# Decay segments of a state-space scan made by ScalarE in place of VectorE, with the copy of the turned states moved behind them

## The edit

VectorE's `segments` goes away. ScalarE makes the segments with the positive part of (bias minus PSUM), one bias column for each head and tile, which is the negative of what VectorE wrote; the exponential then takes them with a scale of minus one. ScalarE works on the segments of a pair ahead of `read_heads`, and copies the first half of the turned states behind `exponent` instead of ahead of `read_heads`.

```diff
--- before.py
+++ after.py
@@ -1741,9 +1741,19 @@
             silu(CG - 1)
             read_rows(0, 1)
 
+            def segments(j):
+
+                act.wait_ge(S["head_psum"], j + 1)
+                if j:
+                    act.wait_ge(S["exp_ready"], j)
+                for hh in range(2):
+                    for c in range(3):
+                        h = c * H + 2 * j + hh
+                        i = fn(seg[:, hh, tok(c)], bank[3 + hh][:, tok(c)], ACT.Relu, scale=-1.0, bias=tm[:, 1, h:h + 1])
+                i.then_inc(S["seg_ready"], 1)
+
             def read_heads(j):
 
-                act.wait_ge(S["seg_ready"], j + 1)
                 if j >= 2:
                     act.wait_ge(S["sn_ready"], 2 * j - 2)
                     act.wait_ge(S["off_read"], j - 1)
@@ -1785,7 +1795,7 @@
                 act.wait_ge(S["seg_ready"], j + 1)
                 if j:
                     act.wait_ge(S["yd_psum"], j)
-                fn(dec, seg, ACT.Exp).then_inc(S["exp_ready"], 1)
+                fn(dec, seg, ACT.Exp, scale=-1.0).then_inc(S["exp_ready"], 1)
 
             def store_states(j):
 
@@ -1842,9 +1852,10 @@
                 if j:
                     read_beside(late)
                     convolved += [n for kind, n in (late,) if kind == "conv"]
-                read_state(j, 0)
+                segments(j)
                 read_heads(j)
                 exponent(j)
+                read_state(j, 0)
                 if jj == 0:
                     read_b(j // 4)
                 read_state(j, 1)
@@ -2296,18 +2307,6 @@
                 dve.tensor_tensor(cbm[0:NS, SEQ:T], bank[7][0:NS, SEQ:T], causal[0:NS, SEQ:T], ALU.mult
                                   ).then_inc(S["cb_ready"], 1)
 
-            def segments(j):
-
-                dve.wait_ge(S["head_psum"], j + 1)
-                if j:
-                    dve.wait_ge(S["exp_ready"], j)
-                for hh in range(2):
-                    for c in range(3):
-                        h = c * H + 2 * j + hh
-                        i = dve.tensor_scalar(seg[:, hh, tok(c)], bank[3 + hh][:, tok(c)], tm[:, 1, h:h + 1],
-                                              0.0, ALU.subtract, ALU.min)
-                i.then_inc(S["seg_ready"], 1)
-
             def sample_states(j, half):
 
                 p = j % 2
@@ -2364,7 +2363,6 @@
             weigh(0)
             for j in range(PAIRS):
                 tiles, late = beside(j), beside(j - 1)[-1] if j else None
-                segments(j)
                 if j:
                     gated(j - 1)
                     use(late)
```

## The computation

```python
a_cum = jnp.cumsum(a.reshape(bsz, nc, q, SSD_HEADS), axis=2)
seg = a_cum[:, :, :, None, :] - a_cum[:, :, None, :, :]
decay = jnp.exp(jnp.where(causal, seg, -jnp.inf)).reshape(bsz, nc, q, q, G, R)
cb = jnp.einsum('bclgn,bcsgn->bclsg', cc, bc)
y_diag = jnp.einsum('bclgsr,bcsgrp->bclgrp', cb[..., None] * decay, xdt)
```

## Baseline

| what | value |
|---|---|
| median of 3 runs | 1535.34 us (1534.7 to 1537.41) |
| the profiled execution | 1537.08 us, span 1535.2 us |
| PE busy | 1424.8 us (93%) |
| DVE busy | 602.3 us (39%) |
| ACT busy | 381.1 us (25%) |
| POOL busy | 202.4 us (13%) |
| granted TensorE clock, mean | 0.981 |

### Its profile

One profiled execution on the slowest core, in us unless ns is written; L12 is line 12 of the kernel. 1 busy time (PEld: TensorE's weight loads), 2 busy tenths in 40 slices (PEclk: granted clock), 3 DMA queues, 4 the chain that ended last, 5 costly groups with the idle time before them and its releaser, 6 DMA issues.

```text
span 1535.2 us, 22060 instructions
## 1 busy us (share of the span) xinstructions
PE 1424.8 (93%) x8519; PEld 830.7 (54%) x8520; DVE 602.3 (39%) x1348; ACT 381.1 (25%) x642; POOL 202.4 (13%) x303
## 2 busy tenths in 40 slices
PE   5999999999999999989999899987999989999996
PEld 4988788788999544434434434432434434434432
DVE  4796888967544152312212212202212113112213
ACT  4556676756332141001001001000000001001002
POOL 4023444335930000000000000000000000000000
PEclk9999999999999999999999999998999999999999
DMA  7443554555444879999999999997999999999996
GB/s 225 147 136 112 145 166 124 170 154 158 148 155 151 328 290 387 427 428 429 427 429 428 429 428 429 428 427 290 406 429 428 429 428 429 428 429 429 429 422 238
DMA packets 127406, 495.85 MB, mean 323 GB/s; under 512 B 7300, under 2 KB 95420, under 8 KB 102200
## 3 DMA queue, kind: packets, MB, share of 16 engines
q1 hardware_dynamic: 89152, 471.75, 76.0%
q10 hardware_dynamic: 35888, 18.88, 4.2%
q0 software_dynamic: 2304, 4.40, 1.0%
HBM read 483.65 MB, written 11.34 MB: 322 GB/s over the span
## 4 chain that ended last, share of the span: by engine, by line
PE 60%; DMA 25%; DVE 8%; issue 3%; SPq 2%; ACT 1%; POOL 1%; DVEq 0%; ACTq 0%; POOLq 0%
DMA ring_b<-in_w_gu 23%; PE bank L1405 18%; PE bank L1488 9%; PE bank L1227 7%; PE bank L1342 3%; PE bank L900 3%; PE bank L909 3%; PE bank L881 3%; PE bank L1243 2%; PE bank L905 2%; PE bank L902 1%; DVE ring_r L2086 1%; SPq L583 1%; DVE arena L2222 1%; DVE arena L2224 1%
## 5 line engine op out<-in xcount | busy, mean ns | idle before, releaser
L1405 PE MATMUL bank<-ring_b,xe 128*64 128x512 f32 x1248 | 346.2, 618 | 36.6 <-DMA ring_b<-in_w_gu 36.5
L1405 PEld LDWEIGHTS bank<-ring_b,xe 128*64 128x64 f32 x1248 | 113.9, 142 | 253.3 <-issue 252.6
L1405 PE MATMUL bank<-ring,xe 128*64 128x512 f32 x768 | 226.0, 594 | 5.0 <-DMA ring<-in_w_gu 4.7
L1488 PE MATMUL bank<-ring,actT 128*64 128x512 f32 x720 | 213.0, 596 | 0.0
L1608 ACT ACTIVATE swi<-swi 128x256 f32<-128x256 f32 x66 | 27.3, 416 | 560.5 <-DVE swi L2535 528.1
L2535 DVE TENSOR_SCALAR swi<-bank 128x256 f32<-128x256 f32 x60 | 25.5, 425 | 314.5 <-PE bank L1405 309.7
L1227 PE MATMUL bank<-rounded,ring_r 128*128 128x320 f32 x912 | 133.7, 308 | 1.7 <-DVE ring_r L2362 1.7
L1227 PEld LDWEIGHTS bank<-rounded,ring_r 128*128 128x128 f32 x912 | 132.8, 188 | 2.6 <-DVE ring_r L2362 2.4
L853 POOL TENSOR_TENSOR kept<-take 128x256 bf16<-128x256 bf16 x15 | 9.2, 612 | 855.2 <-PE bank L1470 855.2
L1405 PEld LDWEIGHTS bank<-ring,xe 128*64 128x64 f32 x768 | 74.6, 137 | 76.4 <-issue 76.4
L1488 PE MATMUL bank<-ring_b,actT 128*64 128x512 f32 x240 | 105.8, 593 | 4.3 <-ACT actT L1970 4.3
(11 more groups left out here) (371 smaller groups left out, 2016.4 us busy)
## 6 DMA issues: line engine op xcount, KB each, us to landing
ring_b<-in_w_gu SPq DMA_DIRECT2D x79, 2048.0 KB, 16.5
ring<-in_w_gu SPq DMA_DIRECT2D x49, 2048.0 KB, 16.7
ring<-in_w_down SPq DMA_DIRECT2D x47, 2048.0 KB, 18.7
ring<-in_w_in SPq DMA_DIRECT2D x32, 1024.0 KB, 5.4
ring_b<-in_w_down SPq DMA_DIRECT2D x15, 2048.0 KB, 14.4
arena<-in_state_ssm ACTq DMA_DIRECT2D x16, 512.0 KB, 4.7
out<-arena ACTq DMA_DIRECT2D x16, 512.0 KB, 3.6
ring<-in_w_branch_ssd SPq DMA_DIRECT2D x8, 1024.0 KB, 5.2
```

What stands on the lines that cost most here:

```text
L1405: mm = pe.matmul(bank[q][side(h), :], xe[:, j, side(h)], moe_slot(2 * i + h, first)[:, 2 * FF * k + 512 * q:2 * FF * k + 512 * q + 512], s ...
L1488: mm = pe.matmul(bank[4 + half][side(h), :], actT[:, f, side(h)], w[:, D * k + 512 * half:D * k + 512 * half + 512], start=False, stop=(f ...
```

## A guess before measuring

The prediction took TensorE as nearly always busy in the loop over 16 head pairs, VectorE next. About 12 us lost against 5 to 9 us given back made 1540 us, range 1529 to 1551.

## Timing with the edit

Change in run time: +1.6%.

The changed kernel takes 1561.16 us (median of 4 runs, 1558.61 to 1562.83) against 1535.4 us before (4 runs): slower by 1.62%, ratio 1.0162 with a 95% interval of 1.0148 to 1.0177. The forecast was 1540 us with a range to 1551, so the direction came true and the size did not: 25.8 us in place of 5.

A forecast was written before the change was run, and what follows sets the result against it.

The forecast's parts named there:

- The mechanism: Pair loop: ScalarE's segments, table load, exponentials and copy stand in one line; TensorE's second turn waits about 2.2 us.
- One reading: Before the change, ScalarE copied the first turned states (0.59 us) in the time in which VectorE made the segments.
- The positive part needs no table of its own: ScalarE's segments in the pair loop: assumed to need no table load of their own.
- three of the eight pairs would hide the wait behind VectorE's work: Pairs with two projection tiles: three wait wholly (6.6 us), two at 1.7 us, three hide it behind VectorE's work.
- the openings of a group: Four openings of a group in the pair loop add 0.5 us of loss each.
- what VectorE gives back: Pair loop: taking the segments off VectorE gives back 5 to 9 us.
- VectorE's segments were on the chain: In the two pairs shown, VectorE's six segment operations stand on the chain with 1.42 and 1.51 us.
- The outcome in which TensorE's stall falls into time that it lost anyway: Pair loop: the stall falls into time already lost to VectorE and 9 us come through, giving about 1527 us.

## Looking back

### Why the prediction had the direction right and the size wrong

**The main cause.** The change has two parts that pull apart. Segments on ScalarE are a gain: with the copy of the turned states left ahead of them (below: the kernel with the copy first) the kernel took 1525.26 us, 10.9 us less than the 1536.11 us that the kernel before took beside it. The copy behind segments, table load and both exponentials is the loss: the only difference between that kernel and the changed one is the place of the copy, and it costs 35.9 us (1561.16 less 1525.26). In the loop over the pairs this is 35.0 us: 22.0 us more in which TensorE stands, waiting for that copy, and 13.0 us more busy time for the same matmuls at a lower granted clock (0.96 against 1.00).

**The mechanism was right.** The prediction said that ScalarE's work would stand in one line, 1.28 us table, 1.6 us segments, 0.66 and 0.74 us exponentials, 0.59 us copy, and that TensorE's second turn of the sample states would wait about 2.2 us for the copy. The changed kernel shows that line: the six positive parts 1.56 us (220.05 to 221.61), table 1.28, exponentials 0.66 and 0.74, copy 0.58. The eight waits sum to 16.2 us, 2.0 us each on average (1.58 to 2.33). One reading was loose: before the change the copy did not run while VectorE made the segments but ahead of them (it ended at 279.35 us, they began at 279.48); only the table load ran beside them. The sum does not hang on it.

**The positive part needs no table of its own**: assumed, and true. ScalarE made 35 table loads of 1283 ns between 100 and 600 us both before and after. The Trainium skill, "ScalarE: Activation LUTs", section "Table sets: the hidden batching unit", lists the positive part (relu) among the cheap functions in every set; the count of loads agrees.

**Step that failed: three of the eight pairs would hide the wait behind VectorE's work.** None did. With the segments gone from VectorE, TensorE waited for it nowhere in the loop: the 5.7 us of waits at `heads`, the spreading of the decays, were gone. VectorE's read of the banks that TensorE turns into idled 39.6 us in the loop (23.8 us before), waiting for TensorE: it was not the one that set the pace. Eight waits came to 16.2 us, where the sum had 10.0 (three whole ones, 6.6, and two at 1.7).

**Step that was mis-sized: the openings of a group.** The first pair of each group of four begins with `open_group`, which needs the same copy. The sum took 0.5 us for each, 2 us in all; TensorE stood 6.2 us there in four waits (1.29 to 1.63), as it has one half tile in front of it, like the second turn in a pair with two projection tiles beside it. At the third group of the changed kernel ScalarE's copy ran from 258.66 to 259.24 us and `open_group` began at 259.35, after 1.63 us of standing.

**Term that was left out: the clock.** The sum took a wait to cost its length. In the changed kernel the granted clock fell to 0.50 (1.2 GHz) behind the 2.01 us wait that ended at 225 us, and seven turns took 1.68 us in place of 0.93. Over the loop TensorE was busy 257.09 us, against 244.10 us for the same matmuls in the kernel with the copy first, whose clock was 1.00 throughout: 13.0 us. About 1.7 us of it (an estimate, from 0.54 over 3.68 us) belong to the loop's start, where the clock fell behind a 1.23 us wait that every kernel has in front of the loop. That the new waits bring on most of the rest is supported by one more run: with the copy between the two exponentials, 0.74 us earlier, TensorE's idle time in the loop fell by 7.6 us and its busy time by 9.6 us, and the kernel took 1541.87 us. It is not shown by itself: waits filled with other matmuls were not tried. The Trainium skill, "TensorE: Matmul & The Clock Gate", section "What's actually happening", says that the array runs at 1.2 or 2.4 GHz by how busy it has been of late; the trace agrees on the two levels, with 0.50 and 1.00 around the wait at 225 us. The kernel before already paid for this: its clock was 0.67 from 241.8 to 247 us, behind a 1.63 us wait at `heads` that ended 0.10 us after VectorE's operations on the sample states (239.58 to 241.72 us).

**The other side of the sum: what VectorE gives back.** The prediction allowed 5 to 9 us. The loop with the copy first is 11.7 us shorter than before (256.09 less 244.42): 6.0 us of waits and 5.7 us of busy time. But the kernel before ran its first pair at half clock, though TensorE waited for nothing in it, and the kernel with the copy first ran it at 1.00: from the first `heads` to the second half tile (L905) the one took 6.74 us and the other 3.80. These 2.9 us no step of the change explains, and with one profile of each kernel it is open whether they recur. Without them 8.8 us are left, inside what the prediction allowed. The reading was right that VectorE's segments were on the chain; that their price, counted by their own length, comes out near is partly luck, as the gain shows up as waits and as clock behind them.

The sum as measured in the loop: 35.0 us lost, 11.7 us given back, 23.4 us in all, where the prediction had 12 lost and 5 to 9 given back. Of the loss, 22.0 us are standing, where the sum had 12, and 13.0 us are busy time, where it had nothing. The outcome in which TensorE's stall falls into time that it lost anyway and the gain comes through, put at 1527 us, is nearly what the half of the change without the reorder gave (1525.26 us), but by another way: there the stall does not arise at all.

**The parts do not add.** With VectorE making the segments, as before, the copy moved behind the exponential costs 15.4 us (1551.55 us); with ScalarE making them the same move costs 35.9 us. In the loops these are 12.0 and 35.0 us, and the gap of 23.1 us has two parts. Some 9.9 us are standing (12.2 us more in the first case, 22.0 in the second): the loop of the first case had waits for VectorE already, and the new waits swallow them. The other 13.2 us are busy time, which did not grow in the first case (249.60 against 249.78 us): there the granted clock was 0.99, with falls behind two waits. Why the clock fell so much more often in the changed kernel stays open.

### What to carry to other kernels

When work moves to an engine, list what that engine must do before the next thing that the bottleneck waits for: a short copy that frees a buffer belongs ahead of the moved work; here, with the copy first, the rest of ScalarE's line held TensorE up by no more than 0.3 us. Price a new wait of TensorE at its length and, as a range, the slower matmuls that can follow it: against the kernel with the copy first, 22.0 us of waits came with 13.0 us more busy time in the changed kernel, but 18.2 us of waits with only 5.5 us when VectorE kept the segments. And test a change of two parts by undoing one: here a gain of 0.66% lay under a net loss of 1.62%.

### What the runs showed of the hardware

A wait of some 2 us can cost the clock, but not each does. In the changed kernel the granted clock fell to 0.50 behind the waits that ended at 171.7, 225.0, 242.6, 259.4, 297.5 and 315.2 us, and stayed at 1.00 behind those that ended at 119.0 (1.29 us), 155.7 (2.01 us), 188.4 (1.63 us), 331.8, 368.1 and 382.9 us. In the kernel with VectorE's segments and the late copy a wait of 2.92 us that ended at 239.0 us left it at 1.00, and one of 2.91 us that ended at 306.3 us was followed by 0.50. Even the wait in front of the loop did so in two kernels, the one before (1.24 us) and the changed one (1.23 us), and in the other three (1.20 to 1.21 us) it left the clock at 1.00. So the length of the wait alone doesn't decide it; what does was not tried.

The table load cost its own 1.28 us and hardly more: the positive parts ended at 221.61 us, the load ran from 221.63 to 222.91, and the exponential began at 222.92. Six positive parts from PSUM took 1.56 us on ScalarE, about what six segments took on VectorE (1.42 and 1.51 us), so neither engine was clearly the better one for the work itself.
